# Quarter products of the gated layers: the fourth product ahead of the third

### Which function is being tuned?

```python
def swiglu(h, w_gu, w_down):
    gate, up = jnp.split(h @ w_gu, 2, axis=-1)
    return (jax.nn.silu(gate) * up) @ w_down
...
        x = x + g2 * swiglu(rmsnorm(x, norm2_g[l]) * (1.0 + sc2) + sh2, w_gu[l], w_down[l])
        if not last:
            ...
            xc = xc + gc2 * swiglu(rmsnorm(xc, norm2_g[l]) * (1.0 + scc2) + shc2, w_gu[l], w_down[l])
```

### What was edited?

P4 of an item comes ahead of its P3. On TensorE P4 waits for ScalarE's copy of P7 alone, and P3, now an item's last, waits for VectorE's addition of P5, as before. The second hidden tile of a pair (f + 1, from P4) is then finished ahead of the first (f, from P3), so the two engines raise and lower it first, and the lowering that is put off is that of tile f, which VectorE does in the next item's P6 step, where it did that of f + 1 in the P5 step. ScalarE's copies into the buffers of the pair, and the first P1 of a pair, wait by the new order. The down projection starts when P4's product is multiplied (its tile 0) and P3's (its tile 1), and takes the last two hidden tiles in the new order.

```diff
-ORDER = ((0, "P7"), (0, "P6"), (1, "P2"), (0, "P5"), (1, "P1"), (0, "P3"), (0, "P4"))
+ORDER = ((0, "P7"), (0, "P6"), (1, "P2"), (0, "P5"), (1, "P1"), (0, "P4"), (0, "P3"))
...
-                    self.item[h].split = it.run.made + it.run.step[i, "P4"]
+                    self.item[h].split = it.run.made + it.run.step[i, "P3"]
... TensorE, by_quarters
-                    pe.wait_ge(*(m.fast_prod if side else m.fast_silu).at(key, 3 * q - 2))
+                    pe.wait_ge(*(m.fast_prod if side else m.fast_silu).at(key, 3 * q - 1))
...
+            elif p == "P4":
+                copied(i, "P7")
             else:
                 added(i, "P5")
...
-            if side and p == "P4":
+            if side and p == "P3":
                 for t in range(2):
                     modulate("hidden", L, 2 * run.pairs[q] + t)
... TensorE, down
+            if f == 1 and L in FAST:
+                pe.wait_ge(*m.fast_prod.end((L, part)))
+            order = list(range(nk))
+            if L in FAST:
+                order[-2:] = nk - 1, nk - 2
+            for at, k in enumerate(order):
...
+                if f == 0 and k == 0 and L in FAST:
+                    pe.wait_ge(*m.fast_silu.end((L, part)))
+                    pe.wait_ge(*m.fast_prod.at((L, part), 3 * len(RUNS[part]) - 2))
+                elif f == 0 and k == 0:
+                    pe.wait_ge(*m.prod_made.at(L, tile0 + nk - 2))
+                if f == 0 and at >= nk - 2:
+                    pe.wait_ge(*m.hid_low.at(L, tile0 + at))
... VectorE, by_quarters
-            dve.wait_ge(*m.hid_high.at(L, f))
+            dve.wait_ge(*m.hid_high.at(L, f ^ 1))
...
-                dve.wait_ge(*m.fast_silu.at(key, 3 * q + 1))
+                dve.wait_ge(*m.fast_silu.at(key, 3 * q + 2))
                 tt(o[:, 0, C], m.silu[:, 0, C], one, ALU.mult).then_inc(m.fast_prod.sem, 1)
...
-                    dve.wait_ge(*m.fast_silu.at(key, 3 * q + 2))
+                    dve.wait_ge(*m.fast_silu.at(key, 3 * q + 1))
...
-            if late is not None and p == "P5":
+            if late is not None and p == "P6":
                 lower(late)
                 late = None
-            if side and p == "P4":
-                lower(f)
-                late = f + 1
+            if side and p == "P3":
+                lower(f + 1)
+                late = f
... ScalarE, by_quarters
                 if p != "P6" and side:
-                    act.wait_ge(*m.hid_low.at(L, f - 2 + t))
+                    act.wait_ge(*m.hid_low.at(L, f - 1 - t if q or r else f - 2 + t))
                 elif p != "P6" and q:
-                    act.wait_ge(*m.fast_prod.at(key, 3 * (q - 1) + 2 * t))
+                    act.wait_ge(*m.fast_prod.at(key, 3 * (q - 1) + t))
...
-                    act.wait_ge(*m.fast_prod.at(key, 3 * q - 2))
+                    act.wait_ge(*m.fast_prod.at(key, 3 * q - 1))
...
+            elif side and p == "P4":
+                late = f + 1, 3 * q + 1
             elif side and p == "P3":
-                late = f, 3 * q + 1
-            elif side and p == "P4":
-                late = f + 1, 3 * q + 2
+                late = f, 3 * q + 2
```

More of the change, by code:

```diff
@@ L1225, in down @@
                 pe.wait_ge(*m.added.at(("down", L, part), per * (f - 3) - 1))
-            for k in range(nk):
+            if f == 1 and L in FAST:
[4 more added lines that the diff above has]
+            for at, k in enumerate(order):
                 if k in (0, nk // 2):
                     weights(g, k // (nk // 2))
[L1229 to L1233, removed]
+                if f == 0 and k == 0 and L in FAST:
[5 more added lines that the diff above has]
+                    pe.wait_ge(*m.hid_low.at(L, tile0 + at))
+                i = mm3(bank[f % 4][:, 0:n], (hi[:, k, :], lo[:, k, :]), (m.a_high[:, k, 0:n], m.a_low[:, k, 0:n]), at == 0, at == nk - 1)
             i.then_inc(m.tile_done.sem, 1)
@@ L1960, in lower @@
             local = f if r == 0 else f - 12
-            dve.wait_ge(*m.hid_high.at(L, f))
+            dve.wait_ge(*m.hid_high.at(L, f ^ 1))
             tt(m.a_low[:, local, :], m.prod[:, f % 2, :], m.a_high[:, local, :].bitcast(F32), ALU.subtract).then_inc(m.hid_low.sem, 1)
-            if f % 2:
-                modulate("hidden", L, f - 1)
+            if f % 2 == 0:
                 modulate("hidden", L, f)
+                modulate("hidden", L, f + 1)
         for j in range(FIRST_SPLIT, LOOK):
```

### Where does the old version spend its time?

How to read it: one execution, slowest core, us unless ns; L and a number is a source line. 1 busy time by engine, 2 the same in 40 slices (tenths; PEclk the granted TensorE clock), 3 DMA queues, 4 the chain that set the end, 5 groups by cost and what they waited for, 6 DMA issues and landing times.

```text
span 2068.9 us, 32856 instructions
## 1 busy us (share of the span) xinstructions
PE 1993.1 (96%) x12934; PEld 1681.7 (81%) x12934; DVE 1397.4 (68%) x2361; ACT 1041.2 (50%) x1942; POOL 425.4 (21%) x324
## 2 busy tenths in 40 slices
PE   6999999999999899999999999999999999999999
PEld 4777677988997787899976567798898777779999
DVE  4394657967987776655564765795898866676555
ACT  3444644542553655654455783453255256555443
POOL 1000416521541003100010341751253100000000
PEclk9999999999999999999999999999999999999999
DMA  9642522538448824556453102244832732115563
GB/s 338 233 142 82 183 67 78 191 113 277 148 154 261 299 96 138 184 173 214 139 190 120 62 17 86 96 165 136 260 101 88 241 106 68 62 61 164 164 214 112
DMA packets 276745, 311.65 MB, mean 151 GB/s; under 512 B 6128, under 2 KB 260208, under 8 KB 269424
## 3 DMA queue, kind: packets, MB, share of 16 engines
q1 hardware_dynamic: 271888, 304.90, 45.3%
q10 hardware_dynamic: 4704, 4.65, 0.7%
HBM read 308.48 MB, written 1.05 MB: 150 GB/s over the span
## 4 chain that ended last, share of the span: by engine, by line
PE 67%; DVE 17%; ACT 6%; POOL 4%; issue 3%; DMA 2%; ACTq 0%; DVEq 0%; POOLq 0%
PE bank L781 65%; DVE weights_low L1551 3%; DVE weights_low L1948 3%; PE bank L790 2%; ACT weights_high L2359 2%; DVE scratch L1543 1%; DVE yT L1543 1%; DMA modulation_slots<-p_modulation_rows 1%; DVE input_low L1543 1%; DVE modulation_slots L1577 1%; DMA parameter_columns<-p_columns 1%; DVE big L2194 1%; DVE big L1543 1%; POOL weight_slots L697 1%; DVE xT L1543 1%
## 5 line engine op out<-in xcount | busy, mean ns | idle before, releaser
L781 PE MATMUL bank<-input_high,weights_high 128*128 128x256 f32 (+1 forms) x2336 | 748.9, 322 | 18.1 <-DVE scratch L1984 9.1
L781 PE MATMUL bank<-input_high,weights_low 128*128 128x256 f32 (+1 forms) x2336 | 735.1, 316 | 0.0
L781 PE MATMUL bank<-input_low,weights_high 128*128 128x256 f32 (+1 forms) x2336 | 713.8, 317 | 2.6 <-DVE input_low L1543 2.6
L1551 DVE TENSOR_TENSOR weights_low<-weight_slots,weights_high 128x1024 fp32r<-128x1024 f32 (+2 forms) x344 | 386.9, 1164 | 187.0 <-ACT weights_high L2359 186.7
L781 PEld LDWEIGHTS bank<-input_high,weights_high 128*128 128x128 f32 x2336 | 439.7, 188 | 77.0 <-issue 25.3
L781 PEld LDWEIGHTS bank<-input_high,weights_low 128*128 128x128 f32 x2336 | 439.7, 188 | 33.1
L781 PEld LDWEIGHTS bank<-input_low,weights_high 128*128 128x128 f32 x2336 | 433.6, 188 | 39.7 <-DVE input_low L1543 6.4
L2359 ACT ACTIVATE weights_high<-weight_slots 128x1024 fp32r<-128x1024 f32 (+2 forms) x348 | 314.4, 950 | 149.7 <-PE bank L781 136.7
L1948 DVE TENSOR_TENSOR weights_low<-weight_slots,weights_high 128x512 fp32r<-128x512 f32 x216 | 233.9, 1102 | 24.7 <-ACT weights_high L2639 22.0
L781 PE MATMUL bank<-hidden_high,weights_high 128*128 128x256 f32 (+1 forms) x704 | 238.4, 339 | 0.6 <-DVE weights_low L1551 0.4
L781 PE MATMUL bank<-hidden_low,weights_high 128*128 128x256 f32 (+1 forms) x704 | 237.3, 337 | 0.0
(11 more groups left out here) (279 smaller groups left out, 2758.4 us busy)
## 6 DMA issues: line engine op xcount, KB each, us to landing
weight_slots<-w_gu SPq DMA_DIRECT2D x44, 1024.0 KB, 5.3
weight_slots<-ffn_w_in SPq DMA_DIRECT2D x44, 1024.0 KB, 5.2
modulation_slots<-p_modulation_rows SPq DMA_DIRECT2D x64, 512.0 KB, 4.8
modulation_slots<-mod_w SPq DMA_DIRECT2D x32, 1024.0 KB, 5.1
modulation_slots<-w_mod SPq DMA_DIRECT2D x28, 1024.0 KB, 6.2
weight_slots<-w_in SPq DMA_DIRECT2D x24, 1024.0 KB, 8.8
weight_slots<-w_down SPq DMA_DIRECT2D x16, 768.0 KB, 5.1
weight_slots<-ffn_w_out SPq DMA_DIRECT2D x16, 768.0 KB, 4.7
```

The source lines that it names most:

```text
L781: return pe.matmul(o, w, r, start=start, stop=stop, skip_group_check=shared)
L1551: tt(m.w_low[:, g % 2, c], m.ring[:, g % SLOTS, c], m.w_high[:, g % 2, c].bitcast(F32), ALU.subtract).then_inc(m.low_made.sem, 1)
```

### What were the times without the change?

| what | value |
|---|---|
| time, median of 3 (range) | 2070.97 us (2070.21 to 2073.69) |
| the profiled execution: its time, its span | 2070.35 us, 2068.9 us |
| TensorE matmul busy | 1993.1 us, 96% |
| VectorE busy | 1397.4 us, 68% |
| ScalarE busy | 1041.2 us, 50% |
| GpSimd busy | 425.4 us, 21% |
| granted clock of TensorE over the span | 0.998 |
| one pair of layer 0, 376.3 to 398.4 us (22.10 us): TensorE, VectorE, ScalarE, GpSimd busy | 21.96, 20.45, 12.19, 12.32 us |

### Faster or slower?

The kernel needs nearly the same time, 0.5% more.

| | before | after |
|---|---|---|
| time, median (range) | 2071.99 us (2070.21 to 2073.69), 4 executions | 2082.72 us (2080.40 to 2084.20), 4 executions |
| ratio after to before, 95% interval | | 1.005 (1.0037 to 1.0063) |
| the profiled execution: its time, its span | 2070.35, 2068.9 us | 2084.20, 2082.7 us |
| VectorE busy | 1397.4 us | 1415.1 us |
| one pair of layer 0: span, VectorE busy | 22.10, 20.45 us | 22.86, 21.62 us |

The kernel is slower by 0.5%. The lines of the code moved by 10 for VectorE and ScalarE: the addition of the fifth product is L1994 (before L1984), the weights' low part L1958 (L1948), the lowering of a hidden tile L1972 (L1962), the copies of products L2694 (L2684), the rounding of weights L2649 (L2639).

The account below looks back on a forecast made before the run. TensorE was taken as nearly full in the quarter stretches, VectorE close behind and pacing the last run. Gains of 4.4 and about 1.5 us, less some 0.4 us, gave 5.5 us: 2065.5 us, range 2061.5 to 2070.5.

Parts of the forecast that it names:

- waits of up to 0.9 us for the fifth addition: TensorE's third product waits for VectorE's addition of the fifth: 9.1 us in 15 waits, all of which could go.
- 5.5 us of the 9.1 us are kept: Whole kernel: net gain of 5.5 us from the removed TensorE waits, since VectorE's work stays the same.
- the first three runs: Runs of quarter products other than the last: 4.4 us gained together.
- the last: Last run, without modulation products, where VectorE sets the pace: about 1.5 us gained of its 4.7 us.
- The new waits: Waits newly made by the change: some 0.4 us lost.
- VectorE stops about 1 us at the handover: VectorE stands until ScalarE's copy (0.39 us) and the first weight rounding behind it are done, about 1 us.
- some 1.6 us of VectorE are free to take that: In the two-item period of 22.10 us, VectorE's free 1.6 us or so can take its new stop.
- The other side: VectorE's stop, about 1 us a pair, sets the pace of all 18 pairs: near 2084 us; slower by over 0.2%: 0.08.

### Why was the prediction wrong?

The main cause: VectorE puts off one step of a pair, the lowering of a finished hidden tile (the subtraction that makes its low part), and in the changed kernel ScalarE's copy of the next pair's second product goes into the buffer that this lowering reads. So the copy waits for VectorE, and VectorE then waits 1.03 us for the weights that ScalarE rounds behind the copy, 14 times (in the four runs of 4, 5, 4 and 5 pairs, after each pair but the last). That handover alone, put into the kernel before, raised it from 2072.87 to 2088.18 us; taken out of the changed kernel, by lowering the tile one step earlier and ahead of the weights, it lowered that one from 2082.72 to 2067.31 us. It costs about 15 us; the new order of the products without it gains about 5 us; the difference, 10 us, is close to the 10.7 us lost.

- *The fourth product needs only the copy of the seventh, and the third gets 1.4 us more, so that waits of up to 0.9 us for the fifth addition go.* Right as a mechanism: with the handover taken out, none of these waits (9.1 us in 15) is left. In the changed kernel as it is they stay at 9.6 us in 14, since VectorE comes later.
- *5.5 us of the 9.1 us are kept.* With the handover taken out the kernel is 5.4 us below the 2072.75 us of the kernel before. That this is the predicted size is luck, as the split was off: the first three runs gave 1.3, 2.6 and 2.6 us (forecast 4.4 us together), and the last lost 1.1 us where 1.5 us were to be gained. The new waits, taken as 0.4 us, came to 5.0 us: TensorE's waits for ScalarE's copies rose from 2.5 to 7.5 us, 4.5 us of that in the last run. A pair there took 21.70 us where it had taken 21.32, with VectorE busy for 21.49 us instead of 20.12.
- *VectorE stops about 1 us at the handover.* Right, to the size: 1.03 us.
- *In the period of 22.10 us some 1.6 us of VectorE are free to take that.* This is the step that failed. 22.10 - 20.45 = 1.65 us was taken as time to spare, wherever in the pair the stop falls. But 1.08 us of it were waits for ScalarE's roundings at two places of the pair in the kernel before:

```profile
386.62 0.69 DVE L1948 TENSOR_TENSOR weights_low<-weight_slots,weights_high 128x512 fp32r<-128x512 f32 x1 [0.57 <-ACT weights_high L2639]
...
390.82 1.48 DVE L1948 TENSOR_TENSOR weights_low<-weight_slots,weights_high 128x512 fp32r<-128x512 f32 x1 [0.51 <-ACT weights_high L2639]
```

The stop grows out of the first of them, right ahead of the addition of the fifth product, for which TensorE waits. With the handover alone put into the kernel before, the second was still there (0.65 us), VectorE's work stayed at 20.36 us a pair and over 2 us of it were idle, and yet the pair rose from 21.82 to 22.59 us. So the free time did not take the stop even where VectorE's work was the same. In the new order that work grew besides, to 21.62 us, because more of it fell beside GpSimd's sums, and the pair took 22.86 us; without the handover it took 21.73 us with 21.33 us of work, so the growth alone did not cost the time.

- *The other side: the stop, about 1 us in each of 18 pairs, falls into the pace, and with half of the 9.1 us gained the kernel ends near 2084 us.* That is what happened, at 2082.72 us. That the number is so close is partly luck, as there were 14 stops and not 18. It was given as the strongest way to the other side and a chance of 0.08; the row that spoke for it was the table's own, VectorE busy for 93% of a pair in which it waits for two other engines.

### What carries over to other kernels?

When a put-off step changes from one tile to another, look who waits for that tile and what the waiter does next for the engine that put it off: here two engines that work in order waited for each other in turn, and VectorE stood for 1.03 us, the time of ScalarE's copy and the first rounding behind it. Doing the step at the start of the next item's work, and not at the last place that is still correct, took this stop away. And an engine that is busy 93% need not have 7% to spare: what counts is whether its idle time lies where the new stop falls, and its instructions can get longer when they are moved.

### What did the runs show of the hardware?

VectorE's subtraction of two SBUF operands (128x512, float32) takes 0.68 us alone and 1.4 to 1.8 us beside GpSimd's tensor_tensor, while its addition of a PSUM and an SBUF operand keeps its 0.41 us in the middle of one. The kernel before, timelines of both engines:

```profile
391.83 1.63 POOL L694 TENSOR_TENSOR weight_slots<-weight_slots 128x512 f32<-128x512 f32 x1
392.23 0.41 DVE L1992 TENSOR_TENSOR scratch<-scratch,bank 128x256 f32<-128x256 f32 x1
392.56 1.45 DVE L1948 TENSOR_TENSOR weights_low<-weight_slots,weights_high 128x512 fp32r<-128x512 f32 x1
...
393.53 1.63 POOL L697 TENSOR_TENSOR weight_slots<-weight_slots 128x512 f32<-128x512 f32 x1
```

The Trainium skill (GPSIMD Engine Reference, section Specifications) says that GpSimd shares its SBUF interfaces with VectorE and contends with VectorE instructions that have two SBUF inputs; the trace agrees, with 0.68 against 1.45 us for two SBUF inputs and 0.41 us unchanged for one. With three of GpSimd's four sums of weights cut short in the changed kernel, the mean of these subtractions fell from 1179 to 784 ns, and the four stretches of quarter products from 546.0 to 520.1 us in sum. Some 14 us of these 26 also go when VectorE only lowers the tile earlier (532.2 us); the other 12 us go with the sums alone, more than the 9.1 us of waits that the change was after. How much of the 12 us is the slower subtraction isn't shown, as the short sums also end earlier and hand their weights on sooner. It was not expected that an engine whose share over the span is 20% costs so much.
